# A hybrid decoder layer on one core: x tiles turned first, GLU between the first scores, one convolution tile on VectorE

## The chip, the core and the metric

The kernel runs on one core of a Trainium2 chip. The metric is the device time of one execution in microseconds (us), the median of several runs. The core has five engines with an instruction stream each: TensorE (PE in the rows; PEld is its weight load), VectorE (DVE), ScalarE (ACT), GpSimd (POOL) and SyncE (SP), which here issues nearly all DMA loads. Each engine works through its stream in order; streams meet at semaphores.

## What is computed

One step of a one-layer decoder for a prompt of 512 tokens and 8 sequences of 8 new tokens with 4096 cached positions each. Width 1024, 8 heads of 64, 512 convolution channels.

```python
h = _rmsnorm(x, g_pre_mix)
z = h @ w_in + b_in                    # q | k | v | cva | cvg
attn = moba_fn(q, k, v)                # per query: top 3 blocks of 256 keys + own block
glu = cva * jax.nn.sigmoid(cvg)
glu_ext = jnp.concatenate([cv_hist, glu], axis=1)
c = _causal_dwconv(glu_ext, w_cv_dw, b_cv_dw)        # 31 taps per channel
c = jax.nn.silu(_layernorm(c, g_cv_ln, b_cv_ln))
c = c @ w_cv_pw + b_cv_pw
x = x + _rmsnorm(jnp.concatenate([attn, c], axis=-1) @ w_out, g_post_mix)
u = _causal_dwconv(jnp.concatenate([ffn_hist, _rmsnorm(x, g_pre_ffn) @ w_up], axis=1), w_ffn_dw, b_ffn_dw)
gate, val = jnp.split(u, 2, axis=-1)
x = x + _rmsnorm((jax.nn.silu(gate) * val) @ w_down, g_post_ffn)
```

## The kernel before

There are 576 tokens: the prompt's 512 in four x tiles of 128, and the 64 sample tokens in a fifth, small tile that is handled first (`XO` is the order 4, 0, 1, 2, 3). Everything is in SBUF once; the paged cache (a batch here is one sequence, eight chunks of 512 positions, 1 MB of K and 1 MB of V each) is streamed through three K buffers and four V buffers.

All five streams are written out by hand, each as one program in a fixed order, so the order of the source is the order of the engine. **Front:** ScalarE sums the squares of an x tile (`x_square`), VectorE scales it (`x_scale`, L1298-1299), TensorE turns it (`x_tile`, L458), VectorE brings it home into `hT` (`x_home`, L1310). TensorE computes the sample tokens' query and key rows (L468), ScalarE copies them, TensorE turns them (L473), VectorE adds the biases (L1333, L1334), copies q out to 16 pieces of `qR` (L1340) and the own keys to `kOwn` (L1344); ScalarE spreads `qR` into `qS` (L946). A K chunk is turned by VectorE (`turn_k`, L1319), whose completion also frees its buffer for SyncE's next K load; there is room for four turned chunks, so a chunk of even number waits for scores that are done.

**A batch** b: `scores(b, j)` on TensorE (L511), j = 0 to 3, two chunks each; ScalarE copies them out as `S` (`put_scores`, L958); VectorE reduces them by block (L1369, L1370) and runs `softmax` (rank comparison L1382, penalty L1389, penalty adds on S L1403); ScalarE takes the exponentials (`exps`, L964); VectorE sums the rows (`row_sums`, L1411); TensorE turns the probabilities (L544), sums the denominators (L530, waits for the row sums) and multiplies by V in eight steps u (`weigh`, L565). VectorE normalizes (`norm_out`, L1416 and L1420), TensorE turns the result (L575). After each `weigh(b, u)` comes `fill(b, u)`, other work of the layer that every engine has its own list of; after steps 2 and 5 TensorE runs `scores(b+1, 0)` and `scores(b+1, 1)`. Before that in each step VectorE turns chunk u of the next batch.

**Other work between:** GLU projections by `glu_group` (L589), their sigmoid by `gate_exp` (ScalarE, L989), `gate` and `glu_values` (VectorE, L1424-1438). The convolution has 4 channel tiles of 31 taps, 124 taps in all: ScalarE makes each product (L1023, L1024) into one of two buffers `prod`, GpSimd adds it to `conv` (L1688, L1691) and so frees the buffer. ScalarE issues three products in a step of batches 0 to 3, four more behind the gates of batches 0 and 1, five around `put_tile` of batches 2 to 4, and what is left in batch 4, step 0. The prompt's attention runs as heads 0 to 3 in batch 4 and 4 to 7 in batch 5: VectorE's `p_stats` (L1452, L1455) gives the maxima, ScalarE the exponentials, VectorE's `p_sums` the reciprocal (L1462), GpSimd's `normalize` the probabilities `pP` (L1702), and TensorE turns them (L660). The convolution's statistics follow in batch 5. After the eight batches come the output projection, the up projection (645 to 975 us) and the down projection.

VectorE's part of a batch, the code that the change touches most:

```python
for u in range(SUPER):
    if b < NB - 1:
        turn_k(b + 1, u)
    if u == 0:
        row_sums(b)
    fill(b, u)
    if b < NB - 1 and u in (3, 6):
        reduce_scores(b + 1, u // 3 - 1)
norm_out(b)
```

## Time and profile before

| | |
|---|---|
| median of 3 runs | 1159.12 us (1158.74 to 1160.27) |
| the profiled execution | 1161.09 us, span 1159.3 us |
| TensorE busy | 976.0 us (84%) |
| VectorE busy | 661.5 us (57%) |
| GpSimd busy | 465.8 us (40%) |
| ScalarE busy | 446.2 us (38%) |
| mean granted clock of TensorE | 0.922 |
| DMA | 205.21 MB, mean 177 GB/s |

The shares are averages over stages with different limits. The page's line of the clock shows dips within the first half, and the DMA engines are busy there in most slices to nine tenths, against two or three tenths in the second half. Of the engines none is busy throughout in the first half, so the order and the waits between the engines matter there; the chain of waits and the engines' rows in order of time are the views to read.

### The profile page before, as it was taken

What the parts mean: (1) busy time and instruction counts of PE and PEld (TensorE: products, weight loads), DVE (VectorE), ACT (ScalarE), POOL (GpSimd) and SP (SyncE); (2) the same over time, 40 slices, a digit from 0 to 9 for tenths busy, and PEclk for the clock granted to TensorE, in tenths of its full rate; (3) what the DMA queues carried; (4) which work ended last, traced back from release to release, by engine and by line L of the source; (5) the groups of instructions that cost most, each with busy time, mean ns of one, the idle gap of its engine ahead of it and who ended that gap; (6) DMA issues with size and microseconds to landing.
All of it is one profiled execution on the core that took longest, in us unless ns stands there. A gap on an engine that the chain in (4) does not pass through costs nothing.

```text
span 1159.3 us, 19670 instructions
## 1 busy us (share of the span) xinstructions
PE 976.0 (84%) x7564; PEld 728.1 (63%) x7564; DVE 661.5 (57%) x915; ACT 446.2 (38%) x890; POOL 465.8 (40%) x413
## 2 busy tenths in 40 slices
PE   2498899787878796857979888999999995999995
PEld 1356665353544354535545558999999994777773
DVE  0759584636545467664461336888888886313214
ACT  1315665666576443424231213333333332134323
POOL 1002846748393522350000325456545652133443
PEclk9799899888889798987988898999999998899998
DMA  9679998979797774996934211322232221022232
GB/s 331 218 247 290 313 299 284 323 233 329 257 328 252 265 236 134 320 370 206 326 86 133 86 37 37 99 84 73 75 109 73 73 73 39 35 86 78 73 87 82
DMA packets 155208, 205.21 MB, mean 177 GB/s; under 512 B 10097, under 2 KB 75634, under 8 KB 155072
## 3 DMA queue, kind: packets, MB, share of 16 engines
q1 hardware_dynamic: 154619, 202.33, 52.8%
q10 hardware_dynamic: 495, 1.62, 0.5%
q8 instruction: 60, 0.98, 0.3%
q14 instruction: 34, 0.28, 0.1%
HBM read 198.59 MB, written 5.68 MB: 176 GB/s over the span
## 4 chain that ended last, share of the span: by engine, by line
PE 60%; DVE 14%; POOL 12%; ACT 8%; issue 3%; DMA 2%; POOLq 0%; SPq 0%; DVEq 0%; ACTq 0%
POOL conv L1691 10%; PE tp L839 6%; PE z L839 6%; PE sc L839 5%; PE z L880 5%; PE z L699 5%; PE ob L839 3%; PE sm L839 3%; PE sc L880 3%; PE tp L880 3%; PE z L589 3%; PE sc L511 2%; PE ob L565 2%; PE z L602 2%; DMA wk<-in_w_in 2%
## 5 line engine op out<-in xcount | busy, mean ns | idle before, releaser
L1691 POOL TENSOR_TENSOR conv<-conv,prod 128x576 f32<-128x576 f32 x120 | 170.4, 1420 | 106.2 <-ACT prod L1024 91.1
L1319 DVE STREAM_TRANSPOSE kT<-kN 128x2048 f32<-128x2048 f32 x64 | 145.4, 2296 | 27.8 <-PE sc L511 15.2
L1728 POOL TENSOR_TENSOR wulo<-wu,wuhi 128x2048 fp32r<-128x2048 f32 x22 | 102.5, 4659 | 23.9 <-ACT wuhi L1139 23.9
L1023 ACT ACTIVATE prod<-glu,consts 128x512 f32<-128x512 f32 x124 | 88.9, 717 | 47.8 <-POOL conv L1691 44.7
L1763 POOL TENSOR_TENSOR wdlo<-wd,wdhi 128x1024 fp32r<-128x1024 f32 x22 | 57.4, 2610 | 107.0 <-ACT wdhi L1256 107.0
L1634 DVE TENSOR_TENSOR cvo<-cvo,sg 128x576 f32<-128x576 f32 x22 | 89.3, 4059 | 0.0
L1612 DVE TENSOR_TENSOR fTlo<-fT,fThi 128x1152 fp32r<-128x1152 f32 x22 | 29.8, 1357 | 103.4 <-ACT fThi L1255 99.2
L565 PE MATMUL ob<-vN,pT 128*32 128x128 f32 x2048 | 75.1, 295 | 15.4 <-DMA vN<-in_cache_v 15.4
L602 PE MATMUL z<-hT,wz 128*128 128x512 f32 x192 | 87.7, 613 | 0.0
L565 PEld LDWEIGHTS ob<-vN,pT 128*32 128x32 f32 x2048 | 62.4, 142 | 30.4 <-DMA vN<-in_cache_v 16.8
L511 PE MATMUL sc<-kT,qS 128*32 128x256 f32 x1024 | 70.9, 424 | 5.4 <-DVE kT L1319 5.4
L1369 DVE TENSOR_REDUCE small<-S 128x8 f32<-128x512 f32 x32 | 21.6, 676 | 92.8 <-ACT S L958 92.6
L699 PE MATMUL z<-wo,hT 128*128 128x512 f32 (+1 forms) x160 | 72.0, 603 | 0.0
L1255 ACT ACTIVATE fThi<-fT 128x1152 fp32r<-128x1152 f32 x22 | 25.7, 1166 | 110.5 <-issue 110.5
L1627 DVE SCALAR_TENSOR_TENSOR cvo<-ux,small,cvo 128x512 f32<-128x512 f32 x88 | 66.2, 752 | 3.1
L1724 POOL TENSOR_TENSOR h2lo<-h2raw,h2hi 128x512 fp32r<-128x512 f32 (+1 forms) x10 | 11.9, 1212 | 139.2 <-ACT h2hi L1162 139.2
L589 PE MATMUL z<-hT,wz 128*128 128x288 f32 x256 | 66.8, 421 | 0.0
L602 PEld LDWEIGHTS z<-hT,wz 128*128 128x128 f32 x192 | 37.1, 197 | 45.1 <-issue 44.8
L544 PE MATMUL tp<-consts,S 128*128 128x128 f32 x128 | 24.8, 358 | 42.8 <-issue 24.8
L589 PEld LDWEIGHTS z<-hT,wz 128*128 128x128 f32 x256 | 49.7, 197 | 16.2 <-issue 2.4
L1757 POOL COPY last<-ux 128x2 f32<-128x2 f32 x44 | 9.9, 226 | 123.8 <-ACT ux L1233 123.8
L1702 POOL TENSOR_SCALAR pP<-pP,small 128x128 f32<-128x128 f32 (+3 forms) x32 | 34.2, 1085 | 54.0 <-DVE small L1462 54.0
(297 smaller groups left out, 2569.9 us busy)
## 6 DMA issues: line engine op xcount, KB each, us to landing
kN<-in_cache_k SPq DMA_DIRECT2D x256, 256.0 KB, 4.4
vN<-in_cache_v SPq DMA_DIRECT2D x256, 256.0 KB, 4.0
wu<-in_w_up SPq DMA_DIRECT2D x44, 512.0 KB, 4.6
wd<-in_w_down SPq DMA_DIRECT2D x22, 512.0 KB, 3.6
wz<-in_w_in SPq DMA_DIRECT2D x20, 512.0 KB, 6.4
wo<-in_w_out SPq DMA_DIRECT2D x1, 4096.0 KB, 14.1
wq<-in_w_in SPq DMA_DIRECT2D x1, 2048.0 KB, 15.1
wk<-in_w_in SPq DMA_DIRECT2D x1, 2048.0 KB, 19.8
```

Source lines behind the costliest of these rows:

```text
L511: ins = pe.matmul(bank[32 * h4:32 * h4 + 32, :].rearrange("p (a g k) -> p a g k", a=2, g=2)[:, :, g, :], qS[:, hc, :], kT[:, 2 * (j % 2):2 ...
L565: ins = pe.matmul(OB[32 * hp:32 * hp + 32, 0:P], w, vN[:, c % 4, i, hp * P:(hp + 1) * P], start=False, stop=(u == SUPER - 1 and i == 3))
L589: ins = pe.matmul(Z[half][:, 0:HALF], wz[:, i % 2, k, u, :], hT[:, k, half * HALF:(half + 1) * HALF], start=(k == 0), stop=(k == KC - 1))
L602: ins = pe.matmul(Z[x % 2][:, 0:TP_], wz[:, x // 2 % 2, k, x % 2, :], hT[:, k, 0:TP_], start=(k == 0), stop=(k == KC - 1))
L699: ins = pe.matmul(Z[nh][0:m, :], mixT[:, k, t * P:t * P + m], wo[:, k, nh * TP_:(nh + 1) * TP_], start=(k == 0), stop=(k == KC - 1))
L839: ins = pe.matmul(bank8[4 * (f % 2) + n][:, 0:HALF], w[:, k, u * P:(u + 1) * P], x[:, k, half * HALF:(half + 1) * HALF], start=(k == 0 and ...
L880: ins = pe.matmul(y_banks[nh][t][0:m, :], x[:, slot, k2, t * P:t * P + m], w[:, slot, k2, :], start=(first and k2 == 0 and j == 0), stop=( ...
L1023: act.activation(dst[:, 0:TP_], glu[:, i, j:j + TP_], ACT.Copy, scale=w_cv[:, i, j:j + 1])
L1319: dve.transpose(kT[:, u % 4, :, :].rearrange("p c (i k) -> p i c k", i=4), kN[:, c % 3, :, :].rearrange("p i (c k) -> p i c k", k=32)).the ...
L1634: me3.then(dve.tensor_tensor(cvo[:, f % 2, 0, :], cvo[:, f % 2, 0, :], sg2[:, f % 2, :], ALU.mult))
L1691: ins = pool.tensor_tensor(conv[:, i, :], conv[:, i, :], prod[:, n % 2, :], ALU.add).then_inc(s["prod_used"], 1)
L1728: pool.tensor_tensor(wulo[f % 2][:, :, :], wu[f % 2][:, :, :, :].rearrange("p k u n -> p k (u n)"), wuhi[f % 2][:, :, :].bitcast(F32), ALU ...
```

## The change

On SyncE the four x tiles are loaded ahead of the weights of q and k, and the first GLU weights ahead of K. On TensorE all five x tiles and the eight transposes of the convolution's history stand ahead of the query and key rows, the first GLU pair ahead of the first scores and the second pair between the first two. ScalarE takes the squares of all x tiles first and half of the copies into `qR`. VectorE has a new `taps`: the fourth convolution tile is multiplied and added there, two instructions a tap, one tap a step in batch 1 and one or two in batches 2 and 3; ScalarE's and GpSimd's taps are the other 93, and ScalarE's products are spread anew, two a step and more of them ahead of the exponentials. VectorE turns the next batch's K chunks one step ahead, chunks 0 and 1 in step 0, before the row sums. A semaphore `conv_last` says that VectorE's tile is done.

```diff
@@ SyncE
+            for t in range(4):
+                sp.dma_start(xA[:, t, :], a["x_prompt"][0, t * P:(t + 1) * P, :]).then_inc(s[f"x_loaded{t}"], 16)
             sp.dma_start(wq[:, :, :], w_in[:, :, 0:DA]).then_inc(s["wq_loaded"], 16)
             sp.dma_start(wk[:, :, :], w_in[:, :, DA:2 * DA]).then_inc(s["wk_loaded"], 16)
-            for t in range(4):
-                sp.dma_start(xA[:, t, :], a["x_prompt"][0, t * P:(t + 1) * P, :]).then_inc(s[f"x_loaded{t}"], 16)
...
+            load_wz(0)
             load_k(0)
             load_k(1)
+            load_k(2)
+            load_wz(1)
+            load_k(3)
             sp.dma_start(wv[:, :, :], w_in[:, :, 2 * DA:3 * DA]).then_inc(s["wv_loaded"], 16)
-            load_k(2)
-            load_wz(0)
-            load_k(3)
-            load_wz(1)
@@ TensorE
+            glu_group(0, 0)
+            glu_group(0, 1)
             pe.wait_ge(s["kown_put"], 1)
             scores(0, 0)
-            glu_group(0, 0)
-            glu_group(0, 1)
+            glu_group(0, 2)
+            glu_group(0, 3)
             scores(0, 1)
             sample_values()
-            glu_group(0, 2)
-            glu_group(0, 3)
@@ ScalarE
                 if b < 4:
-                    taps(3)
-                elif b == 4 and u == 0:
-                    taps(CT * CW)
+                    taps(2)
...
                 if b in (0, 1):
                     gate_exp(2 * b + 1, 0)
+                    taps(3)
                     gate_exp(2 * b + 1, 1)
                     taps(4)
                 if b in TILES_IN:
+                    taps(4)
+                    put_tile(TILES_IN[b][0])
                     taps(3)
-                    put_tile(TILES_IN[b][0])
-                    taps(2)
@@ VectorE
+            def taps(count):
...
+                for j in range(tap["n"], min(tap["n"] + count, CW)):
+                    w = w_cv[:, i, j:j + 1]
...
+                    dve.scalar_tensor_tensor(dst[:, 0:TP_], glu[:, i, j:j + TP_], w, dst[:, 0:TP_], ALU.mult, ALU.add)
+                    ins = dve.scalar_tensor_tensor(ds, gx[:, :, j:j + NT], w, ds, ALU.mult, ALU.add)
...
@@ VectorE, fill
+                if b == 1:
+                    taps(1)
+                elif b in (2, 3):
+                    taps(1 + u % 2)
@@ VectorE, a batch
                     if b < NB - 1:
-                        turn_k(b + 1, u)
+                        for ahead in ((0, 1) if u == 0 else (u + 1,) if u < 7 else ()):
+                            turn_k(b + 1, ahead)
                     if u == 0:
                         row_sums(b)
                     fill(b, u)
@@ GpSimd
-            for n in range(CT * CW):
+            for n in range((CT - 1) * CW):
```

ScalarE's stream behind the last scores of batch 0, before (`sig` is the gate's exponential, `prod` a tap's product, `S` the scores whose exponentials follow):

```order
L989 ACTIVATE sig<-z,small 128x288 [waits z1_done,z1_put] x2
L1023 ACTIVATE prod<-glu,consts 128x512 [waits hist_put,glu_clear,z1_put]
L1024 ACTIVATE prod<-glu,consts 128x64
L1023 ACTIVATE prod<-glu,consts 128x512
L1024 ACTIVATE prod<-glu,consts 128x64
L1023 ACTIVATE prod<-glu,consts 128x512 [waits prod_used]
L1024 ACTIVATE prod<-glu,consts 128x64
L1023 ACTIVATE prod<-glu,consts 128x512 [waits prod_used]
L1024 ACTIVATE prod<-glu,consts 128x64
L964 ACTIVATE S,small<-S,small 128x8x128 [waits nb_ready] x2
```

The same place of the changed kernel, where four more products stand between this piece and the exponentials of S:

```order
L987 ACTIVATE sig<-z,small 128x288 [waits z1_done,z1_put]
L1021 ACTIVATE prod<-glu,consts 128x512 [waits hist_put,glu_clear,z1_put]
L1022 ACTIVATE prod<-glu,consts 128x64
L1021 ACTIVATE prod<-glu,consts 128x512
L1022 ACTIVATE prod<-glu,consts 128x64
L1021 ACTIVATE prod<-glu,consts 128x512 [waits prod_used]
L1022 ACTIVATE prod<-glu,consts 128x64
L987 ACTIVATE sig<-z,small 128x288 [waits z1_done,z1_put]
L1021 ACTIVATE prod<-glu,consts 128x512 [waits prod_used]
L1022 ACTIVATE prod<-glu,consts 128x64
```

Three products now precede the second half of the gate, and seven in all precede the exponentials instead of four.

VectorE's stream at the start of batch 1's steps, before (`kT<-kN` is a turned K chunk, the `small` row with `probs_ready` the row sums):

```order
L1438 SCALAR_TENSOR_TENSOR glu<-z,consts,sig 128x8x8
L1319 STREAM_TRANSPOSE kT<-kN 128x4x16x32 [waits scores_done,kn_full1]
L1411 TENSOR_TENSOR small<-small 128x2 [waits den_done,probs_ready]
L1319 STREAM_TRANSPOSE kT<-kN 128x4x16x32 [waits kn_full2]
L1319 STREAM_TRANSPOSE kT<-kN 128x4x16x32 [waits scores_done,kn_full0]
```

And of the changed kernel, where `conv` is a tap of the fourth tile:

```order
L1435 SCALAR_TENSOR_TENSOR glu<-z,consts,sig 128x8x8
L1322 STREAM_TRANSPOSE kT<-kN 128x4x16x32 [waits scores_done,kn_full1]
L1322 STREAM_TRANSPOSE kT<-kN 128x4x16x32 [waits kn_full2]
L1408 TENSOR_TENSOR small<-small 128x2 [waits den_done,probs_ready]
L1526 TENSOR_SCALAR conv<-glu,consts 128x512 [waits hist_put,glu_clear,z1_put]
L1527 TENSOR_SCALAR conv<-glu,consts 128x64
L1322 STREAM_TRANSPOSE kT<-kN 128x4x16x32 [waits scores_done,kn_full0,dve_step]
L1529 SCALAR_TENSOR_TENSOR conv<-glu,consts,conv 128x512
L1530 SCALAR_TENSOR_TENSOR conv<-glu,consts,conv 128x64
```

A second chunk stands ahead of the row sums, and a tap behind every chunk.

VectorE's stream in batch 5, steps 5 and 6, before (the rows on `z` and `sm` are the statistics of the fourth prompt head, the RECIPROCAL starts its normalization):

```order
L1319 STREAM_TRANSPOSE kT<-kN 128x4x16x32 [waits kn_full2]
L1466 COPY hT<-sc 128x512 [waits pv2_done]
L1452 TENSOR_REDUCE small<-z 128x1 [waits ps_done]
L1455 TENSOR_SCALAR small<-small 128x1 [waits pexp,dve_step]
...
L1319 STREAM_TRANSPOSE kT<-kN 128x4x16x32 [waits scores_done,kn_full0]
L1462 RECIPROCAL small<-small 128x4 [waits pnorm,pexp]
```

And of the changed kernel:

```order
L1322 STREAM_TRANSPOSE kT<-kN 128x4x16x32 [waits scores_done,kn_full0]
L1463 COPY hT<-sc 128x512 [waits pv2_done]
L1449 TENSOR_REDUCE small<-z 128x1 [waits ps_done]
L1452 TENSOR_SCALAR small<-small 128x1 [waits pexp,dve_step]
...
L1322 STREAM_TRANSPOSE kT<-kN 128x4x16x32 [waits kn_full1]
L1459 RECIPROCAL small<-small 128x4 [waits pnorm,pexp]
```

The chunk that waits for scores stood behind the statistics and stands ahead of them now.

## Rows read from the trace of the kernel before

**Rows 1.** The page, costliest groups: line, engine, operation | busy, mean ns | idle, releaser.

```profile
L1691 POOL TENSOR_TENSOR conv<-conv,prod 128x576 f32<-128x576 f32 x120 | 170.4, 1420 | 106.2 <-ACT prod L1024 91.1
```

**Rows 2.** Busy by stretch: us, PE, PEld, DVE, ACT, POOL, clock, DMA share, GB/s.

```profile
105.00:165.00 60.00, 53.68 (x572) 40.02 (x571) 41.27 (x53) 38.42 (x82) 39.61 (x28) 0.91 0.90 297
...
645.00:975.00 330.00, 318.09 (x2233) 298.49 (x2233) 250.56 (x337) 100.85 (x199) 163.26 (x207) 0.98 0.23 68
```

**Rows 3.** The chain of waits, front: start us, us, what.

```profile
22.34 8.73 PE z L468 x32
...
55.14 2.48 PE sc L511 x32
57.62 9.05 PE z L589 x32
...
88.65 1.93 PE sc L511 x32
```

**Rows 4.** VectorE in order of time, front: start us, us, operation [idle before <-releaser].

```profile
12.48 0.22 DVE L1327 CAST mask<-consts 128x128 bf16<-128x128 f32 x1
...
34.79 1.29 DVE L1310 TENSOR_TENSOR hT<-sc,consts 128x512 f32<-128x512 f32 x2 [0.75 <-PE sc L458]
...
36.18 0.75 DVE L1299 TENSOR_SCALAR xA<-xA,small 128x1024 f32<-128x1024 f32 x1
...
37.63 4.76 DVE L1340 COPY qR<-qTs 32x256 f32<-32x256 f32 x16
```

**Rows 5.** Three lines of VectorE over the run: ns min/median/max, first and last start.

```profile
L1382 DVE TENSOR_TENSOR rank<-small x16: 413/424/1622, 94.1 to 594.7; 128x256 f32<-128x256 f32 x16
```

```profile
L1403 DVE TENSOR_TENSOR S<-S,small x32: 681/684/1898, 98.9 to 601.0; 128x512 f32<-128x512 f32 x32
```

```profile
L1424 DVE TENSOR_SCALAR sig<-sig x4: 460/1035/1660, 67.2 to 164.0; 128x576 f32<-128x576 f32 x4
```

**Rows 6.** GpSimd and VectorE in order of time, softmax of batches 0 and 1.

```profile
100.62 2.30 POOL L1688 TENSOR_SCALAR conv<-prod,consts 128x576 f32<-128x576 f32 x1 [69.31 <-ACT prod L1024]
...
160.42 3.71 DVE L1403 TENSOR_TENSOR S<-S,small 128x512 f32<-128x512 f32 x4
161.69 5.28 POOL L1691 TENSOR_TENSOR conv<-conv,prod 128x576 f32<-128x576 f32 x3 [8.60 <-ACT prod L1024]
```

**Rows 7.** The tile cvo of the up stage: ns min/median/max, first and last start.

```profile
L1627 DVE SCALAR_TENSOR_TENSOR cvo<-ux,small,cvo x88: 750/752/754, 703.9 to 973.4; 128x512 f32<-128x512 f32 x88
L1628 DVE SCALAR_TENSOR_TENSOR cvo<-ux,small,cvo x88: 276/279/4653, 704.6 to 974.1; 128x64 f32<-128x64 f32 x88
```

**Rows 8.** TensorE and VectorE in order of time, batches 0 and 1.

```profile
110.20 0.50 PE L530 MATMUL ob<-small,consts 128*128 128x1 f32 x4
173.01 0.98 PE L530 MATMUL ob<-small,consts 128*128 128x1 f32 x4 [1.68 <-DVE small L1411]
...
202.48 2.31 DVE L1319 STREAM_TRANSPOSE kT<-kN 128x2048 f32<-128x2048 f32 x1 [2.02 <-DMA kN<-in_cache_k]
208.70 0.69 DVE L1369 TENSOR_REDUCE small<-S 128x8 f32<-128x512 f32 x1 [3.91 <-ACT S L958]
212.25 0.13 DVE L1416 RECIPROCAL small<-ob 128x1 f32<-128x1 f32 x1
218.03 0.69 DVE L1369 TENSOR_REDUCE small<-S 128x8 f32<-128x512 f32 x1 [5.26 <-ACT S L958]
```

**Rows 9.** GpSimd, TensorE and VectorE in order of time, prompt heads in batches 4, 5.

```profile
382.14 7.62 POOL L1691 TENSOR_TENSOR conv<-conv,prod 128x576 f32<-128x576 f32 x5 [22.85 <-ACT prod L1024]
394.29 2.81 PE L660 MATMUL tp<-consts,pP 128*128 128x128 f32 x10 [8.31 <-POOL pP L1702]
485.79 0.29 DVE L1452 TENSOR_REDUCE small<-z 128x1 f32<-128x128 f32 x1 [0.76 <-PE z L651]
489.76 2.31 DVE L1319 STREAM_TRANSPOSE kT<-kN 128x2048 f32<-128x2048 f32 x1 [1.09 <-PE sc L511]
496.56 0.98 PE L660 MATMUL tp<-consts,pP 128*128 128x128 f32 x7 [0.68 <-POOL pP L1702]
```

More of the change, by code:

```diff
@@ L460, in x_tile @@
                     ins.then_inc(s["xt_done"], 1)
-            x_tile(0)
+            for i in range(TT):
+                x_tile(i)
+            pe.wait_ge(s["hist_loaded"], 32)
+            for r in range(2):
+                for c in range(CT):
+                    ins = pe.transpose((OB, SM)[r][:, c * 120:(c + 1) * 120], histN[0:120, r, c * P:(c + 1) * P],
+                                       ident[0:120, 0:120])
+                ins.then_inc(s["hist_done"], 1)
             pe.wait_ge(s["ht_ready"], 2)
@@ L1010, in taps @@
             def taps(count):
-                for n in range(tap["n"], min(tap["n"] + count, CT * CW)):
+                for n in range(tap["n"], min(tap["n"] + count, (CT - 1) * CW)):
                     i, j = n // CW, n % CW
@@ L1025, in taps @@
                                    scale=w_cv[:, i, j:j + 1]).then_inc(s["prod_put"], 1)
-                tap["n"] = min(tap["n"] + count, CT * CW)
+                tap["n"] = min(tap["n"] + count, (CT - 1) * CW)
             def put_rows():
@@ L1162, in h2_upper @@
                     act.activation(h2hi[:, 4 * j:4 * j + 4, t * P:t * P + tok(t)], raw, ACT.Copy).then_inc(s["h2_hi"], 1)
-            act.wait_ge(s["qr_ready"], 1)
+            put_states()
+            act.wait_ge(s["q_put"], 1)
+            qR5 = qR[:, :, :].rearrange("p (h x) t -> p h x t", x=4)
+            for g in (2, 3):
+                for x in range(4):
+                    ins = act.activation(qR5[32 * g:32 * g + 32, :, x, :], qTs[32 * x:32 * x + 32, :, :], ACT.Copy)
+            ins.then_inc(s["qr_ready"], 1)
+            act.wait_ge(s["qr_ready"], 2)
             spread_q(0)
-            put_states()
-            put_scores(0, 0)
             gate_exp(0, 0)
             gate_exp(0, 1)
+            put_scores(0, 0)
             put_scores(0, 1)
@@ L1327, in _ @@
             dve.tensor_copy(causal16, causal).then_inc(s["mask_put"], 1)
-            x_scale(1)
-            x_home(1)
-            x_scale(2)
+            for i in range(1, TT):
+                x_scale(i)
+                x_home(i)
             dve.wait_ge(s["qkt_done"], 1)
@@ L1337, in _ @@
             qR5 = qR[:, :, :].rearrange("p (h x) t -> p h x t", x=4)
-            for g in range(4):
+            for g in range(2):
                 for x in range(4):
@@ L1345, in _ @@
             ins.then_inc(s["kown_put"], 1)
-            x_home(2)
-            x_scale(3)
-            x_home(3)
-            x_scale(4)
             turn_k(0, 0)
-            x_home(4)
-            for u in range(1, 4):
-                turn_k(0, u)
+            turn_k(0, 1)
             def put_sample_values():
```

48 lines of the change are left out of this document (30 added, 18 removed).

## The prediction

> **What bounds the kernel now.** I read the busy time by stretch first. In the up projection TensorE works 318.09 of 330 us [rows 2]; the change touches nothing there or behind it, so what it is worth is decided in the first 645 us. In the stretch from 105 to 165 us, which stands for the eight batches, no engine is full: TensorE 53.68 of 60, VectorE 41.27, ScalarE 38.42, GpSimd 39.61, the DMA engines 0.90 of the time [rows 2]. There a wait counts only where TensorE, which runs in a fixed order, stands for it.
>
> The chain of waits shows the front: the query and key rows (8.73 us from 22.34), scores(0,0) at 55.14, a GLU pair of 9.05 us behind it, scores(0,3) at 88.65 [rows 3]. Between 31.07, where the rows end (22.34 + 8.73), and 55.14 TensorE waits mostly for VectorE: turned x tiles, 16 copies of q (4.76 us) [rows 4] and the turning of K chunks, 2.31 us each [rows 8].
>
> Then GpSimd, with 120 convolution adds of 1.420 us [rows 1]. They do harm in three ways. **First**, VectorE's operations that read two operands from SBUF grow when they meet a GpSimd add: the rank comparison takes 0.413 us alone and up to 1.622, the penalty add on S 0.681 and up to 1.898, the gate's add 0.460 and up to 1.660 [rows 5], 1.2 us more each, about the rest of one add. The place is seen at 160.42: four penalty adds take 3.71 us (3.7 less 4 x 0.68 is 1.0 too long) while GpSimd makes three adds from 161.69 [rows 6]; the gate's add behind them, the last of its line at 164.0, is the one of 1.660 or near it [rows 5]. In batch 0 GpSimd starts at 100.62 only [rows 6], when the softmax is almost through. **Second**, ScalarE's products wait for free buffers, so its copies of scores lag: VectorE waits 3.91 and 5.26 us for S at 208.70 and 218.03 [rows 8]. **Third**, in batch 4 five adds of 7.62 us stand ahead of the first prompt head's normalization, and TensorE waits 8.31 us for it [rows 9].
>
> **The change part by part.** All prices are relative to the profiled run (1161.09 us with a span of 1159.3; the median is 1159.12, 0.2% lower, and the sum is applied to the median).
>
> *Front.* VectorE is free at 12.70 (12.48 + 0.22). A tile needs 0.75 of scaling, a wait of 0.75 for its first half and 1.29 of bringing home [rows 4], with what lies between 3.0 us; with TensorE at half clock 3.7. Four tiles end at 24.7 to 27.5; the eight history transposes (estimated like the x tile's eight) add up to 1.8. The query and key rows start at some 28 instead of 22.34 and end at 36.7. Behind them only 10.5 us remain: 2.5 of copy, turn and bias, half the copies (2.4), the own-key copies (1.2) and two transposes (2 x 2.2). ScalarE's half of the copies runs beside these. scores(0,0) comes at 47 instead of 55.14; the first GLU pair now fits before it. From there to scores(0,3) it was 33.5 us; the pair of 9.05 is gone, which leaves about 24.4. So scores(0,3) starts at some 71.6 instead of 88.65: **-17.0**. Bounds: -7, if the K chunks or the x loop set the pace (eight of them must have landed by then), and -19, at full clock throughout.
>
> *Batch 0.* ScalarE gets three products between the two gate exponentials, so GpSimd starts some 4 us earlier and makes seven adds in one run, in the middle of the softmax. I count six operations that are blocked and weren't before (four penalty adds, the gate's add, one small one): 6 x 1.2 = 7.2. VectorE now turns two chunks ahead of the row sums, not one: +2.2. Those stood without slack, since TensorE's sum of the denominators starts at 110.20, right behind them [rows 8]. Less 0.4 that TensorE has left there: **+9.0** (0 to +11). *Batch 1* had three adds there and gets seven: 4 x 1.2 = 4.8, and +2.2, where TensorE waited 1.68 us for the row sums already [rows 8]: **+7.0** (0 to +9).
>
> *Batches 2 to 4.* Seven adds stand there instead of five in batches 2 and 3: two operations more each, 4 x 1.2: **+4.8**. By batch 4 one add is left, and the rank comparison gets its 2.4 back: **-2.4**.
>
> *Ends of batches 1 to 3.* VectorE's last stretch in batch 1 was chunk 6 (done at 204.8), reduction (held until 208.70 by S), chunk 7, normalization at 212.25 [rows 8]. With two products a step instead of three S is in time; now come a tap, chunk 7, a tap, the reduction (1.36), a tap. A tap has no row of its own; its form has one in the up stage, a multiply-add with both streams in SBUF: 0.752 for 512 columns and 0.279 for 64 [rows 7], 1.03 us. Unhindered the normalization comes 0.7 earlier in batch 1; batch 2 has five taps there and ends 1.3 later, batch 3 four and 0.3 later. With GpSimd at work 60% of the time (two adds of 1.5 us in a step of 5) each of the two instructions loses 0.6 x 0.7 on average, 0.85 per tap: +1.9, +5.7, +3.8. Behind it the reductions lose about 2.0 of their wait of 5.26 in each batch, because the copy of S that lagged is in time and only the last one still follows TensorE. Sum 11.4 - 6.0 = **+5.4**, between -5.1 (never blocked) and +16.5 (every GpSimd add of the last three steps blocks one instruction). I take the value between, since the row of this form fits neither end: 0.752 of 88 was never lengthened, yet its partner of 64 columns once took 4.653 [rows 7], though GpSimd was at work in half of that stage (163.26 of 330 us [rows 2]).
>
> The Trainium skill (page "SBUF — State Buffer", section "Who interferes with whom") says that a VectorE instruction with two SBUF inputs contends with a GpSimd instruction that reads SBUF, and speaks of an exclusive lock in which the later one waits out the whole instruction. The rows on rank and penalty agree (1.2 us more); the 0.752 us row does not show it. By the page alone the ends would stand nearer to +16.5 and the sum some 11 us higher; by the 0.752 us row alone at -5.1.
>
> *Prompt heads.* Batch 4: the five adds are gone, TensorE's wait of 8.31 shrinks to about 1.2: **-7.1** (0 to -8.3). But turning one chunk ahead moves chunk 6 from step 6 to step 5, ahead of the statistics of the fourth head. It waits for the scores that TensorE gives only at the end of step 5: the statistics began at 485.79, chunk 6 at 489.76 after a wait on them [rows 9]. Now the statistics start at 492.0 (489.76 + 2.31), take 2.9, and chunk 7 (2.2) stands ahead of the reciprocal that starts the normalization: 497.8 instead of 492.0. TensorE, which had 0.68 us of wait for it at 496.56 [rows 9], stands that much longer. Batches 4 and 5 alike: 2 x 5.8 = **+11.6** (0, if TensorE's order has work to catch up, to +13).
>
> *Without a price:* the halved copies and spreading on ScalarE (it waits there), the semaphore for the last tap (the tap ends in batch 3, its readers come in batch 5), the weights loaded before K (they are read first). Turning ahead frees K buffers earlier, worth at most a few us of V waits; bound 0 to -4, taken at 0.
>
> Sum: -17.0 + 9.0 + 7.0 + 4.8 - 2.4 + 5.4 - 7.1 + 11.6 = **+11.3**. 1159.1 + 11.3 = **1170.4 us**.
>
> **The rivals.** *A, the adds hardly meet the softmax.* If GpSimd's runs fall beside operations with one SBUF input (transposes, reductions), as the multiply-adds of 0.752 us did 88 times [rows 7], the blocking in batches 0 to 3 is gone. What is left: -17.0 + 4.4 (second transposes) - 2.4 - 5.1 - 7.1 + 11.6 = -15.6: **1143.5**, faster. The place is the softmax and the ends of batches 0 to 3, which hold 6.8 + 4.8 + 4.8 + 10.5 = 26.9 us of blocking in the sum; below 13 of these the kernel is faster. Against it: in batch 1 three adds already cost two operations a good microsecond each [rows 5, 6]. *B, half the blocking:* +11.3 - 13.4 = -2.1, **1157.0**. For it: VectorE and GpSimd may fall into step. *C, the front gives only 7 us*, because loads or x tiles set its pace, the rest as forecast: +11.3 + 10.0 = +21.3, **1180.4**. For it: the DMA engines are at 0.90 [rows 2]. With it I count the upper bound of the ends of batches 1 to 3 (every add blocks: +11.1, 1181.5).
>
> **How the numbers follow.** Forecast 0.53, with its own range 1162 to 1178; A 0.22; B 0.15; C 0.10. This measurement tells 0.2% from no change, 1156.8 to 1161.4. Faster: A, and half of B: 0.30. The same: the rest of B and the forecast's lower edge: 0.10. Slower: 0.60. The range for 8 in 10 is 1143 to 1182: it cuts A in half, and only the end of C lies outside.
>
> **What would show it.** Right: scores(0,3) near 72 us; penalty adds and the gate's add of batches 0 and 1 near 1.9 and 1.6 us; the sum of denominators of batch 0 some 8 us behind what the front's gain alone would give, at about 102 and not 93; a wait of TensorE of 5 to 6 us for the fourth head's normalization in batches 4 and 5; the wait of 8.31 gone. Wrong: taps near 1.0 us all through and a softmax that stays as long as before (A); scores(0,3) after 80 us (C); or the fourth head in time, which takes 11.6 us off the sum.

## The result and the profile after

The changed kernel takes 1172.74 us (median of 5 runs, 1170.12 to 1180.6) beside 1160.27 of the kernel before: a ratio of 1.011 with a 95% interval of 1.0066 to 1.0153, so it is slower by some 12 us. The forecast was +11.3 us. The profiled execution took 1170.12 us with a span of 1168.3, 9.0 more than the span before; it is the fastest of the five.

The page of the changed kernel, costliest groups (line, engine, operation | busy, mean ns | idle time before, what ended most of it), answers [rows 1]:

```profile
L1322 DVE STREAM_TRANSPOSE kT<-kN 128x2048 f32<-128x2048 f32 x64 | 146.3, 2300 | 92.9 <-PE sc L509 72.7
L1720 POOL TENSOR_TENSOR conv<-conv,prod 128x576 f32<-128x576 f32 x90 | 132.5, 1472 | 133.0 <-ACT prod L1022 122.4
```

The K chunks' row of the kernel before:

```profile
L1319 DVE STREAM_TRANSPOSE kT<-kN 128x2048 f32<-128x2048 f32 x64 | 145.4, 2296 | 27.8 <-PE sc L511 15.2
```

GpSimd's adds fell from 120 to 90, but one is 1.472 us long on average instead of 1.420. VectorE stands 92.9 us ahead of its K chunks, 72.7 of them for TensorE's scores (before it was 27.8 us and 15.2). That is the wait which turning ahead has put into its stream.

The chain of waits after, front (start us, us, what), answers [rows 3]:

```profile
28.18 7.04 PE z L476 x32
37.55 9.69 PE z L587 x32
47.24 1.86 PE sc L509 x32
...
71.12 2.67 PE sc L509 x32
```

The query and key rows start at 28.18 (predicted 28), scores(0,0) at 47.24 (47) and scores(0,3) at 71.12 (71.6), where it was 88.65. VectorE's last work ahead of scores(0,0), two K chunks, ends at 45.53 (41.03 + 4.50):

```profile
41.03 4.50 DVE L1322 STREAM_TRANSPOSE kT<-kN 128x2048 f32<-128x2048 f32 x2
```

So it is not VectorE that sets the start at 47.24 but TensorE's own GLU pair, which ends there (37.55 + 9.69).

The rest is read best as a running difference: the start of the same instruction after, less its start before, in the two traces. The rank comparison stands for the start of a softmax, the first multiplication with V in step 0 for the start of the fill steps.

| place | before, us | after less before |
|---|---|---|
| rank, batch 0 | 94.1 | -16.8 |
| step 0, batch 0 | 111.5 | -12.8 |
| rank, batch 1 | 155.6 | -15.0 |
| step 0, batch 1 | 174.4 | -8.2 |
| rank, batch 2 | 221.6 | -7.6 |
| step 0 / step 1, batch 2 | 240.7 / 250.4 | -5.0 / -6.5 |
| rank, batch 3 | 287.2 | -2.9 |
| step 0 / step 1, batch 3 | 305.7 / 315.3 | -0.4 / -2.0 |
| rank, batch 4 | 352.5 | -0.2 |
| step 0, batch 4 | 374.8 | -2.4 |
| step 3, batch 4 (behind the first head) | 399.1 | -9.1 |
| rank, batch 5 | 436.7 | -0.2 |
| step 0, batch 5 | 453.8 | +0.2 |
| rank, batch 6 | 514.8 | +10.0 |
| step 0, batch 7 | 616.6 | +9.6 |

The front's gain is there and is gone again by batch 4; the two batches with the prompt heads then make the loss.

The four penalty adds of batch 0 in the kernel before:

```profile
98.91 2.49 DVE L1403 TENSOR_TENSOR S<-S,small 128x512 f32<-128x512 f32 x4
```

In the softmax of batches 0 and 1 the changed kernel's VectorE, GpSimd and TensorE show, in order of time (start us, us, operation [idle before <-releaser]), against [rows 6] and [rows 8]:

```profile
82.08 4.91 DVE L1400 TENSOR_TENSOR S<-S,small 128x512 f32<-128x512 f32 x4
82.73 10.21 POOL L1720 TENSOR_TENSOR conv<-conv,prod 128x576 f32<-128x576 f32 x6
86.91 1.66 DVE L1421 TENSOR_SCALAR sig<-sig 128x576 f32<-128x576 f32 x1
97.97 0.61 PE L528 MATMUL ob<-small,consts 128*128 128x1 f32 x4 [2.27 <-DVE small L1408]
...
143.11 11.88 POOL L1720 TENSOR_TENSOR conv<-conv,prod 128x576 f32<-128x576 f32 x7 [12.01 <-ACT prod L1022]
147.59 6.13 DVE L1400 TENSOR_TENSOR S<-S,small 128x512 f32<-128x512 f32 x4
153.64 1.67 DVE L1421 TENSOR_SCALAR sig<-sig 128x576 f32<-128x576 f32 x1
164.80 0.98 PE L528 MATMUL ob<-small,consts 128*128 128x1 f32 x4 [7.18 <-DVE small L1408]
```

Four penalty adds take 4.91 and 6.13 us instead of 2.49 and 3.71, the gate's add 1.66 and 1.67 (0.46 undisturbed), and in batch 1 TensorE's wait for the row sums is 7.18 us instead of 1.68.

In the prompt heads' batches, against [rows 9]:

```profile
384.71 0.98 PE L658 MATMUL tp<-consts,pP 128*128 128x128 f32 x7 [1.98 <-POOL pP L1731]
...
410.50 2.31 DVE L1322 STREAM_TRANSPOSE kT<-kN 128x2048 f32<-128x2048 f32 x1 [9.07 <-PE sc L509]
413.31 0.27 DVE L1449 TENSOR_REDUCE small<-z 128x1 f32<-128x128 f32 x1
414.52 0.37 ACT L1051 ACTIVATE pP<-z,small 128x128 f32<-128x128 f32 x1 [14.26 <-DVE small L1452]
418.13 0.90 PE L658 MATMUL tp<-consts,pP 128*128 128x128 f32 x3 [5.98 <-ACT pPT L1064]
...
500.06 0.90 PE L658 MATMUL tp<-consts,pP 128*128 128x128 f32 x3 [5.99 <-ACT pPT L1064]
```

TensorE's wait for the first head fell from 8.31 to 1.98. Chunk 6 waits 9.07 us for the scores with the fourth head's statistics behind it; ScalarE waits 14.26 us for these; and TensorE waits 6.0 us, in both batches alike, for a copy (pPT) that stands on ScalarE behind the fourth head's exponentials.

TensorE's granted clock fell there too. Each row has the stretch in us and its length, the busy times of PE, PEld, DVE, ACT and POOL, then PEclk (1.00 is 2.4 GHz, 0.50 is 1.2 GHz), DMA share and GB/s; first before, then after:

```profile
398.00:442.00 44.00, 37.81 (x415) 21.93 (x407) 26.67 (x44) 14.50 (x35) 12.81 (x10) 1.00 0.67 226
470.00:513.00 43.00, 37.54 (x411) 21.79 (x403) 25.34 (x38) 17.34 (x37) 18.88 (x13) 1.00 0.94 343
```

```profile
406.80:410.00 3.20, 3.20 (x33) 1.58 (x36) 0.00 (x0) 0.00 (x0) 0.00 (x0) 0.50 0.43 161
417.00:423.70 6.70, 5.57 (x39) 2.85 (x40) 2.18 (x4) 2.00 (x5) 4.27 (x4) 0.50 0.18 57
488.70:491.90 3.20, 3.20 (x33) 1.54 (x36) 0.00 (x0) 0.00 (x0) 0.00 (x0) 0.50 0.57 214
499.00:505.60 6.60, 5.54 (x39) 2.85 (x40) 2.11 (x4) 1.93 (x5) 5.56 (x5) 0.50 0.14 44
```

The kernel before ran these steps of both batches at the full clock. In the changed kernel each batch has two stretches at half clock: one during the scores at the end of step 5, with TensorE busy ahead of it, and one that begins while TensorE stands for pPT and covers what follows. Step by step the running difference grows, in batch 4 and batch 5 alike, by 1.64 us at the first, by 5.75 in the wait, and by 1.5 behind it, at the second.

### The profile page after: what moved, and what is told of

It is laid out like the page before. It is cut to its first block, busy times and chain, and to the rows that moved or that the text cites. A ratio compares the mean times of both kernels' runs of the same rounds, so it can differ in the third digit from the quotient of the medians.

```text
span 1168.3 us, 19625 instructions
## 1 busy us (share of the span) xinstructions
PE 987.9 (85%) x7564; PEld 732.2 (63%) x7564; DVE 719.1 (62%) x969; ACT 421.4 (36%) x836; POOL 426.2 (36%) x382
## 4 chain that ended last, share of the span: by engine, by line
PE 64%; DVE 17%; ACT 6%; issue 5%; SPq 3%; DMA 2%; POOL 1%; POOLq 0%; DVEq 0%; ACTq 0%
PE tp L838 6%; PE z L838 5%; PE sc L838 5%; PE z L879 5%; PE z L697 5%; PE sc L509 4%; PE z L600 3%; PE ob L838 3%; PE sm L838 3%; PE sc L879 3%; PE tp L879 3%; PE ob L563 3%; SPq L315 2%; PE z L587 2%; DVE kT L1322 2%
## 5 line engine op out<-in xcount | busy, mean ns | idle before, releaser
L1322 DVE STREAM_TRANSPOSE kT<-kN 128x2048 f32<-128x2048 f32 x64 | 146.3, 2300 | 92.9 <-PE sc L509 72.7
L1720 POOL TENSOR_TENSOR conv<-conv,prod 128x576 f32<-128x576 f32 x90 | 132.5, 1472 | 133.0 <-ACT prod L1022 122.4
L1663 DVE TENSOR_TENSOR cvo<-cvo,sg 128x576 f32<-128x576 f32 x22 | 93.7, 4260 | 0.0
L509 PE MATMUL sc<-kT,qS 128*32 128x256 f32 x1024 | 79.8, 465 | 3.3 <-DVE kT L1322 3.3
L1021 ACT ACTIVATE prod<-glu,consts 128x512 f32<-128x512 f32 x93 | 66.4, 714 | 31.1 <-POOL conv L1720 29.4
L1258 ACT ACTIVATE fThi<-fT 128x1152 fp32r<-128x1152 f32 x22 | 25.7, 1166 | 110.2 <-issue 110.2
L956 ACT ACTIVATE S<-sc 128x512 f32<-128x512 f32 x32 | 35.6, 1114 | 77.4 <-PE sc L509 77.4
L509 PEld LDWEIGHTS sc<-kT,qS 128*32 128x32 f32 x1024 | 36.3, 131 | 35.8 <-issue 20.6
## 6 DMA issues: line engine op xcount, KB each, us to landing
wo<-in_w_out SPq DMA_DIRECT2D x1, 4096.0 KB, 14.2
xA<-in_x_prompt SPq DMA_DIRECT2D x4, 512.0 KB, 11.7
```

What stands on the lines that cost most here:

```text
L509: ins = pe.matmul(bank[32 * h4:32 * h4 + 32, :].rearrange("p (a g k) -> p a g k", a=2, g=2)[:, :, g, :], qS[:, hc, :], kT[:, 2 * (j % 2):2 ...
L1021: act.activation(dst[:, 0:TP_], glu[:, i, j:j + TP_], ACT.Copy, scale=w_cv[:, i, j:j + 1])
L1322: dve.transpose(kT[:, u % 4, :, :].rearrange("p c (i k) -> p i c k", i=4), kN[:, c % 3, :, :].rearrange("p i (c k) -> p i c k", k=32)).the ...
L1663: me3.then(dve.tensor_tensor(cvo[:, f % 2, 0, :], cvo[:, f % 2, 0, :], sg2[:, f % 2, :], ALU.mult))
L1720: ins = pool.tensor_tensor(conv[:, i, :], conv[:, i, :], prod[:, n % 2, :], ALU.add).then_inc(s["prod_used"], 1)
```

## The experiments

Each group of runs has its own runs of the kernel before, whose medians lie between 1158.2 and 1161.6 us. So kernels of different groups are compared by how far each stands from its own kernel before: the changed kernel is 12.5 us above it, and "against before" in what follows means this. Where a place is named, the difference is between the starts in the profiles, and each kernel has one.

**The prompt heads.** In batches 4 and 5 the chunks are turned in their own step again:

```diff
-for ahead in ((0, 1) if u == 0 else (u + 1,) if u < 7 else ()):
+for ahead in (u,) if b in HEADS_AT else ((0, 1) if u == 0 else (u + 1,) if u < 7 else ()):
```

> The changed kernel, but in batches 4 and 5, which hold the prompt heads, VectorE turns chunk u of the next batch in step u as before, and the row sums follow the first chunk. My theory: the chunk that waits for scores ahead of the fourth head's statistics costs 9 us in batch 4 and 9.8 in batch 5 (running difference to the kernel before: -9.1 at step 3 of batch 4, -0.2 at the next softmax, +0.2 at the first step of batch 5, +10.0 at the next softmax). So both are gone: about 18 us less than the changed kernel, 1172.7 - 18 = 1154 to 1156. Rival: the heads wait for ScalarE's exponentials whatever the order of the chunks: not more than 4 us less, 1168 or later, and TensorE's wait of 6.0 us for pPT in both batches stays.

Measured 1158.38 us (ratio to before 1.0002, 0.9988 to 1.0016), 0.1 us above before, so 12.3 less than the changed kernel; the theory had the cause and expected some 6 us too much of it. TensorE's waits in batches 4 and 5 (engine, line, waited for: us in total, times, longest us), first of the changed kernel, then of this one:

```profile
PE tp L658 <- ACT pPT L1064: 14.4, 8, 6.0
...
PE tp L658 <- POOL pP L1731: 4.0, 2, 2.1
```

```profile
PE tp L658 <- POOL pP L1731: 5.3, 4, 2.0
PE tp L658 <- ACT pPT L1064: 3.2, 8, 0.4
```

The waits of 6.0 us are gone. From step 3 of batch 4 to the first step of batch 7 the running difference now moves from -5.2 to -0.7, 4.5 us, where the changed kernel lost 18.7, so 14.2 us are gone. They are the two waits (5.75 each) and the loss at half clock behind each (1.5). The stretch at half clock during the scores of batch 4 is still there (410.6 to 414.0, 1.6 us), so that part does not come from the order of the chunks. In the kernel without GpSimd's adds, below, the same places lose 17.5 us, so the adds are not the cause either. In this profile batch 0 cost 7.7 us and not 4.0: its penalty adds took 6.15 us. In the four other profiles below with the same softmax of batch 0 they took 6.12 or 6.13; the changed kernel's own profile (4.91) was a light one.

**One chunk of it.** Which chunk? The next kernel turns all chunks ahead as changed, but in these batches chunk 6, with 7 behind it, in step 6:

```diff
-for ahead in ((0, 1) if u == 0 else (u + 1,) if u < 7 else ()):
+for ahead in ((0, 1) if u == 0 else () if b in HEADS_AT and u == 5 else (6, 7) if b in HEADS_AT and u == 6 else (u + 1,) if u < 7 else ()):
```

> The changed kernel, but in batches 4 and 5 chunk 6 alone, with chunk 7 behind it, is turned in step 6 and not in step 5, so that the fourth head's statistics don't stand behind it; the other chunks are turned ahead as changed. My theory: of the 18 us between the changed kernel and the one with nothing ahead in these batches (1158.4) this one chunk makes 14 to 16: 1157 to 1161, and TensorE's waits of 6.0 us for pPT are gone. Rival: chunk 4, turned in step 3 ahead of the second head's reciprocal after a wait of 5.5 us, costs as much: 1164 to 1168.

Measured 1167.72 us (1.0052, 1.0034 to 1.007): my theory missed, and the number is in the rival's range. The waits of 6.0 for pPT are gone (0.42 is the longest), but TensorE waits 2.85 and 2.86 us for the fourth head's normalization instead, ahead of which VectorE now turns two chunks and not one:

```profile
423.13 0.98 PE L658 MATMUL tp<-consts,pP 128*128 128x128 f32 x7 [2.85 <-POOL pP L1731]
...
501.44 0.98 PE L658 MATMUL tp<-consts,pP 128*128 128x128 f32 x7 [2.86 <-POOL pP L1731]
```

The edit put a second chunk ahead of the reciprocal, so it does not separate chunk 6 cleanly. What is shown: the wait for pPT hangs on chunk 6; moving it gives back about half of what the kernel above gave (6.4 of 12.3 us against before, 7.0 of 14.2 in the profiles). Of the 11.7 us that these batches still lose in the profile, 4.4 are the two new waits (2.85 each where it was 0.67 and 0.68 before). Most of the rest falls in places where the clock is at half and was not before (400.7 to 404.2, 424.6 to 428.0 and others). The rival's mechanism, chunk 4 ahead of the second head, is not shown by this.

**No chunk ahead at all.**

```diff
-for ahead in ((0, 1) if u == 0 else (u + 1,) if u < 7 else ()):
-    turn_k(b + 1, ahead)
+turn_k(b + 1, u)
```

> The changed kernel with no K chunk turned ahead in any batch (chunk u in step u, one chunk ahead of the row sums), everything else as changed. My theory: besides the 18 us of the prompt heads, the second transpose of 2.2 us ahead of the row sums is gone where TensorE waits for them, in batches 0, 1, 2 and 3, 4 to 8 us more: 1146 to 1151. Rival: turning ahead frees K buffers a step earlier, so without it the K loads come later and the ends of batches 1 to 3 wait longer: 1154 or more, no better than with the prompt heads' batches alone.

Measured 1146.01 us (0.9902, 0.9871 to 0.9933): another 12 us than with the heads' batches alone. The second transpose costs in batch 1, where TensorE's wait for the row sums falls from 7.18 to 5.0, and the end of batch 1 gains 1.3 instead of losing 0.5. Beside that kernel's profile, batches 0 to 3 take 6.1 us less between rank and step 0, where the row sums stand, and 8.1 less from there to the next rank, in the fill steps and ends. The rival falls: if K loads come later, it costs less than this gains.

**The front alone,** with 124 taps on ScalarE and GpSimd and no chunk ahead; the diff is the front's part of the one shown ahead of the prediction.

> The kernel before with the front alone (x tiles loaded and turned first, GLU around the first scores, ScalarE's half of the copies); all 124 taps on ScalarE and GpSimd and the K chunks turned in their step. My theory: the first softmax starts 16.8 us earlier and keeps that, since nothing of it is turned into a wait: 1160 - 17 = 1141 to 1146. Rival: the loads can't follow; K and V chunks are waited for in batches 0 to 2 and give back 6 to 12 us: 1149 to 1156.

Measured 1141.91 us (0.9859, 0.9835 to 0.9883). The running difference is -16.6 at the first step of batch 0, of batch 4 and of batch 6 alike. So the front's gain is neither eaten by loads nor by anything else. Against before this kernel gains 16.3 us, so the rest of the change costs 28.8 (25.7 in the profiles).

**The adds left out.** GpSimd makes no add after the first tap of a tile:

```diff
-ins = pool.tensor_tensor(conv[:, i, :], conv[:, i, :], prod[:, n % 2, :], ALU.add).then_inc(s["prod_used"], 1)
+pool.sem_inc(s["prod_used"], 1)
```

> The changed kernel with GpSimd's 90 convolution adds left out (the first tap of each of the three tiles is still written, the other products are made and dropped), so nothing of GpSimd stands beside VectorE in batches 0 to 3. My theory: the adds are what lengthens VectorE. The four penalty adds take 2.5 us in every batch, the gate's add 0.46, the rank pair 0.76, every tap 0.75 and 0.28 (now up to 1.985 and 1.428), and the batches come 4 + 5 + 3.4 + 3.4 us earlier for the softmax and 3 to 8 us for the ends: about 1148 to 1156. Rival: the long times come from something else, such as waits on VectorE's own results or the DMA's writes: some penalty adds stay at 1.9 us and some taps over 1.2.

Measured 1149.16 us in one run. VectorE's taps, the changed kernel's two lines first, then this kernel's (ns min/median/max, first and last start):

```profile
L1529 DVE SCALAR_TENSOR_TENSOR conv<-glu,consts,conv x30: 708/751/1985, 167.6 to 343.1; 128x512 f32<-128x512 f32 x30
```

```profile
L1530 DVE SCALAR_TENSOR_TENSOR conv<-glu,consts,conv x30: 272/280/1428, 168.2 to 343.7; 128x64 f32<-128x64 f32 x30
```

```profile
L1529 DVE SCALAR_TENSOR_TENSOR conv<-glu,consts,conv x30: 708/711/760, 160.6 to 320.7; 128x512 f32<-128x512 f32 x30
L1530 DVE SCALAR_TENSOR_TENSOR conv<-glu,consts,conv x30: 276/280/297, 161.2 to 321.4; 128x64 f32<-128x64 f32 x30
```

And the softmax of batch 0:

```profile
81.42 2.49 DVE L1400 TENSOR_TENSOR S<-S,small 128x512 f32<-128x512 f32 x4
83.82 0.45 DVE L1421 TENSOR_SCALAR sig<-sig 128x576 f32<-128x576 f32 x1
```

No tap is longer than 0.760 and 0.297 us, no gate's add than 0.460, no penalty add than 0.709. What lengthens VectorE is GpSimd's add, and an add of some 1.4 us costs a blocked instruction 1.2 us whatever its own size. Up to the rank of batch 4 this kernel stands at -22.7, the changed one at -0.2: the blocking is worth 22.5 us there (the products' lag on ScalarE in it), beside the 26.9 that the prediction counted.

**The products behind the exponentials.** The seven products are issued behind the exponentials and the turned probabilities:

```diff
 gate_exp(2 * b + 1, 0)
-taps(3)
 gate_exp(2 * b + 1, 1)
-taps(4)
...
 spread_q(b + 1)
+if b < 5:
+    taps(7)
```

> The changed kernel, but ScalarE's seven products of batches 0 to 4 that stand ahead of the exponentials stand behind them, so that GpSimd has nothing to add while VectorE is in the softmax. My theory: VectorE's operations with two SBUF operands are no longer blocked there; four penalty adds take 2.5 us instead of 4.9 and 6.1 in batches 0 and 1, the gate's add 0.46 instead of 1.66, the rank steps of batches 2 and 3 1.5 instead of 4.9: about 4, 5, 3.4 and 3.4 us, of which the fills take some back, 10 to 15 us less than the changed kernel: 1158 to 1163. Rival: the blocking only moves, since the seven adds now meet VectorE's taps and ScalarE's copies of scores in the fill steps: within 4 us of the changed kernel, 1169 to 1176.

Measured 1159.62 us (1.0011, 0.9991 to 1.0031), 11 less than the changed kernel against before: the theory. With the chunks not turned ahead, however:

> The changed kernel with both: no chunk turned ahead, and the seven products behind the exponentials. My theory: the two costs stand one behind the other on TensorE's path and add up, so of 1146.0 the softmax gives back some 11 to 13 us more: 1132 to 1136. Rival: they share the same cover (what the row sums no longer wait for, the ends of the batches wait for): 1140 to 1144.

Measured 1151.51 us (0.9911, 0.9877 to 0.9945). That is 10.1 us less than before, where the kernel with the products ahead of the exponentials had 12.2: no gain, and the two intervals cover each other. Neither theory had that. Nothing is blocked in the softmax (2.5 us of penalty adds in every batch), but TensorE's waits for the normalization in batches 0 to 3 grew; first the kernel with no chunk ahead and the products ahead of the exponentials, then this one:

```profile
PE tp L573 <- DVE oN L1417: 16.5, 3, 9.3
```

```profile
PE tp L573 <- DVE oN L1415: 40.8, 4, 14.2
```

The adds that left the softmax come later in the fill steps, and there they meet VectorE's taps. The same with all 124 taps on GpSimd, the front alone:

> The front alone (all 124 taps on ScalarE and GpSimd, no chunk ahead), with the four or five products of batches 0 to 4 behind the exponentials. My theory: the adds in the softmax cost the kernel before too, 2.4 us in batch 1 and about 3 us each in batches 2, 3 and 4: 1141.9 - 8 to 11 = 1131 to 1134. Rival: GpSimd, which has 31 adds more here, starts later and has not caught up by batch 4, where TensorE already waits 8.3 us for it: 1140 or more.

Measured 1147.97 us (0.9873, 0.983 to 0.9916): the rival. Against before it gains 13.7 us and the front alone 16.3, which the intervals do not separate; the 8 to 11 us that the theory expected are not there. In the profile the two kernels stand alike until step 1 of batch 4 (-17.0 and -16.6), where ten adds are left instead of five and this one loses 4.1 us. The ends of batches 0 to 3 wait 27.9 us in all for the normalization instead of 9.5.

**The taps in the middle.** In the kernel with no chunk ahead and the products behind, VectorE's 31 taps stand in steps 1 to 4 of the three batches:

```diff
-if b == 1:
-    taps(1)
-elif b in (2, 3):
-    taps(1 + u % 2)
+if b in (1, 2, 3) and 1 <= u <= 4:
+    taps(2 if b == 1 else 3)
```

> As the kernel with no chunk ahead and the products behind the exponentials, but VectorE's taps stand in steps 1 to 4 of batches 1 to 3 (two or three a step) instead of in every step, so none is near the normalization. My theory: the taps cost only at the ends of the batches (about 1.5 to 3.5 us each in batches 2 and 3 after the change, running difference), where TensorE waits for the normalization: 3 to 7 us less than that kernel. Rival: in the middle they delay chunks 4 and 5, for which TensorE's next scores wait: the same or up to 4 us more.

Measured 1134.76 us (0.9772, 0.9724 to 0.9819): 17 us less than the kernel with no chunk ahead and the products behind, more than expected. The wait for the normalization falls from 40.8 to 11.2 us, and 17.2 us of waits for chunks take part of its place:

```profile
PE sc L509 <- DVE kT L1320: 17.2, 4, 4.9
PE tp L573 <- DVE oN L1415: 11.2, 4, 3.4
```

With the products ahead of the exponentials, as the change has them:

> The changed kernel with no chunk turned ahead and VectorE's taps in steps 1 to 4 of batches 1 to 3, the seven products where the change has them, ahead of the exponentials. It tells which of its two edits makes the kernel with both (1134.8) faster than the one with no chunk ahead alone (1146.0). My theory: both are needed. The taps in the middle clear the ends of batches (about 1, 5 and 4 us lost in batches 1 to 3), but the softmax of batches 0 to 3 stays blocked by 10 to 14 us: 1140 to 1146. Rival: the place of the taps is all: 1133 to 1137, and the place of the products is worth nothing.

Measured 1137.67 us (0.9756, 0.97 to 0.9812), four runs with one far below the others (1126.30). The two intervals cover each other: with the taps in the middle the place of the products is worth nothing that these runs can tell, although the profiles differ by 6 us. The rival holds, within 0.7 us of its range. And the taps in the middle with the chunks turned ahead, one edit of the changed kernel:

> The changed kernel with one edit: VectorE's taps stand in steps 1 to 4 of batches 1 to 3 (two or three a step) and not in every step. It measures the term for the ends of batches 1 to 3, +5.4 in the prediction, by itself. My theory: the taps between chunk 6 and the normalization are that term, so 5 to 8 us less than the changed kernel, 1165 to 1168 beside 1172.7. Rival: with the chunks turned ahead the ends wait for S and for K loads anyway: within 2 us of the changed kernel, 1171 or more.

Measured 1170.95 us (1.0082, 1.0059 to 1.0104), within 2 us of the changed kernel (2.3 against before): the rival's number. So without turning ahead the place of the taps is worth 17 us with the products behind and some 12 with them ahead (24.0 us below before instead of 12.2), and with turning ahead nothing that these runs can tell. VectorE's stream in batch 2 shows where the two differ; first the changed kernel with the taps in the middle:

```profile
251.38 2.31 DVE L1322 STREAM_TRANSPOSE kT<-kN 128x2048 f32<-128x2048 f32 x1 [4.20 <-PE sc L509]
253.62 0.75 DVE L1529 SCALAR_TENSOR_TENSOR conv<-glu,consts,conv 128x512 f32<-128x512 f32 x1
254.29 1.42 DVE L1530 SCALAR_TENSOR_TENSOR conv<-glu,consts,conv 128x64 f32<-128x64 f32 x1
255.75 1.98 DVE L1529 SCALAR_TENSOR_TENSOR conv<-glu,consts,conv 128x512 f32<-128x512 f32 x1
257.65 1.42 DVE L1530 SCALAR_TENSOR_TENSOR conv<-glu,consts,conv 128x64 f32<-128x64 f32 x1
...
279.65 0.48 PE L573 MATMUL tp<-consts,oN 128*128 128x128 f32 x1 [9.18 <-DVE oN L1417]
```

Then with no chunk ahead (products ahead of the exponentials in both):

```profile
239.14 0.71 DVE L1529 SCALAR_TENSOR_TENSOR conv<-glu,consts,conv 128x512 f32<-128x512 f32 x1
239.77 0.28 DVE L1530 SCALAR_TENSOR_TENSOR conv<-glu,consts,conv 128x64 f32<-128x64 f32 x1
240.08 1.90 DVE L1529 SCALAR_TENSOR_TENSOR conv<-glu,consts,conv 128x512 f32<-128x512 f32 x1
241.90 1.44 DVE L1530 SCALAR_TENSOR_TENSOR conv<-glu,consts,conv 128x64 f32<-128x64 f32 x1
...
248.08 2.31 DVE L1322 STREAM_TRANSPOSE kT<-kN 128x2048 f32<-128x2048 f32 x1
...
265.46 0.47 PE L573 MATMUL tp<-consts,oN 128*128 128x128 f32 x1 [4.20 <-DVE oN L1417]
```

Turned ahead, chunk 4 stands at step 3 and waits 4.20 us for TensorE's next scores (6.56 in the changed kernel), with the taps of that step behind it. The taps themselves are hardly dearer for it: in both kernels GpSimd makes 11.3 us of adds without a pause (from 249.22 and from 240.02), and a tap that meets them takes 3.3 to 3.4 us instead of 1.0. What differs is the wait: without turning ahead the taps of step 3 use that time, and the chunk behind them finds its scores done. TensorE waits 9.18 us for the normalization at the end of the batch in the one, 4.20 in the other. That the 4.20 us of waiting make this difference is argued from the order and not tested by itself.

**Everything but the front,** that is the kernel of 1134.76 us with the front of before:

> The kernel before with what the fastest kernel so far has besides the front: VectorE's tile in steps 1 to 4 of batches 1 to 3, the seven products behind the exponentials, no chunk ahead; the front as before. My theory: the front (-16.6) and the rest are independent, and the rest is worth 27.0 - 16.6 = 10 us of the 27.0 by which the first step of batch 7 came earlier there: 1160 - 10 = 1148 to 1152. Rival: the rest gains only when the front has made room, or the other way round: 1157 or more, or 1144 and less.

Measured 1152.44 us (0.9927, 0.9895 to 0.9958), 8 us less than before, at the upper edge of the theory; its running difference at the first step of batch 7 is -9.0. With the front's -16.6 that makes -25.6, against the -27.0 of the kernel with both: they add up.

## Why the prediction was right, point by point

The direction and the parts held. That the sum came within 1.2 us (+12.5 beside +11.3) is in part luck: the heads cost 7.1 us more than priced, and gains that the prediction did not foresee take 5.3 off.

- **Front, -17.0:** -16.8 in the trace, and the three starts are within 0.5 us. That it is kept is shown by the front alone. The path to scores(0,0) was another, and its time came out by luck: the rows end at 35.2 and not at 36.7, VectorE's work behind them takes 10.3 us (priced 10.5) and would have let the scores start at 45.5, but the GLU pair, which was said to fit before them, holds TensorE until 47.24.
- **Batch 0, +9.0:** 4.0 in the profiled run, 7.7 to 8.3 in the three profiles of kernels with the same code in that batch (the heads' kernel, the one with chunk 6 back, the one with the taps in the middle and the chunks ahead), whose penalty adds took 6.12 to 6.15 us. The term was a little high, and the profiled run met fewer adds; that can be part of the difference between its +9.0 and the +12.5 of the medians. The sum of denominators, said to start at about 102 and not at 93, starts at 97.97 in the profiled run, at 100.25 to 101.56 in those three and at 93.72 with the front alone.
- **What is blocked:** the prediction speaks of operations that read two operands from SBUF and counts the gate's add among them. That one reads one tile and a constant, and grew all the same (0.46 to 1.66 us). The count was right, the condition too narrow.
- **Batch 1, +7.0:** 6.8 (from -15.0 to -8.2).
- **Softmax of batches 2 and 3, +2.4 each, and of batch 4, -2.4:** 2.6, 2.5 and -2.2.
- **Ends of batches 1 to 3, +5.4:** 0.5 + 3.6 + 1.8 = 5.9. The size is right and the working behind it is not. A tap was taken at 1.03 us and 0.85 of blocking; in GpSimd's run it costs up to 3.4, elsewhere 1.0. And the prediction saw no wait there, while chunk 4 waits for scores ahead of step 3's taps. Moving the taps away from the ends gave 2.3 us against before, within the noise, so the term is not the number of taps between chunk 6 and the normalization, as the prediction put it; without turning ahead the same move gave 12 and 17 us, so it is the two changes together.
- **First head, -7.1:** -6.7 (from -2.4 to -9.1).
- **Fourth head, +5.8 in each of two batches:** the mis-sized term. Between step 3 of batch 4 and the rank of batch 5 the trace loses 8.9, and in batch 5 9.8, 18.7 in all instead of 11.6. The cause holds (with the chunks back in their step 12.3 us are gone against before, and 14.2 of the 18.7 in the trace), but not the place: TensorE stands 6.0 us for the third head's copy on ScalarE, which follows the fourth head's exponentials, and not for the fourth head's normalization, for which it does not wait at all. The 5.8 fits the 5.75 of that wait by luck: it is reckoned for another wait, and its own working (statistics at 492.0, 2.9 of them, a chunk of 2.2) ends at 497.1 and not at 497.8, which makes 5.1. What the term leaves out is TensorE's clock, which the prediction reckons with in the front alone: in each batch 1.6 and 1.5 us are lost where the granted clock is at half and was full before, 6.3 of the 7.1 us by which the term is short. Why the clock falls during the scores is open; this is read from one profile of each kernel.
- **Not foreseen:** 2.2 us gained in the fill steps of batch 0, and 1.5 and 1.6 between steps 0 and 1 of batches 2 and 3. There the granted clock was 0.83 in both batches before and is 0.98 and 1.00 after; the front alone shows the first of them too (1.5), so they are clock and not work that the change has saved. They make up for most of what the heads cost beyond the forecast: -16.8 + 4.0 + 6.8 + 5.1 - 2.2 + 5.9 - 6.7 + 18.7 = 14.8, less these 5.3 is 9.5, beside 9.6 at the first step of batch 7 (the rest is rounding and smaller shifts).
- **The rivals:** A and B fall with the penalty adds and the kernel without adds (22.5 us of blocking up to batch 4, where A has none and B 13.4), C with scores(0,3) at 71.12.
- **The rule of the Trainium skill** (page "SBUF — State Buffer", section "Who interferes with whom") on two SBUF inputs holds for the taps as well: 1.985 and 1.428 us beside GpSimd's adds, 0.760 and 0.297 at most without them. The 0.752 us row [rows 7] was no counter-example: none of those 88 multiply-adds starts while a GpSimd add runs, though 43 run beside one of its small copies. The one of 64 columns that took 4.653 us starts at 745.17, behind an add of 4.62 us that starts at 745.12. A few lines further in the same loop the blocking stood on the page of before, on average 4.059 us for a product of two SBUF tiles that takes 0.75 undisturbed:

```profile
L1634 DVE TENSOR_TENSOR cvo<-cvo,sg 128x576 f32<-128x576 f32 x22 | 89.3, 4059 | 0.0
```

So the rows of before already spoke for blocking, against the lower bound of the ends of batches.

## What to carry to other kernels

An engine that is asked to work ahead takes its waits ahead too: before an instruction is moved up, look for what it waits for and for what stands behind it, here statistics and taps that had nothing to do with the chunk. Work given to VectorE to relieve GpSimd is cheap only where GpSimd does not work; with no chunk turned ahead, 31 taps at the same total cost 12 to 17 us more or less by the steps in which they stood. A wait of TensorE can cost more than its length: here 6.0 us of standing were followed by 1.5 us lost at half clock, so read the granted clock behind a wait before pricing it. And parts of a change that are good by themselves should be tried by themselves: the front alone is 1.4% faster than the kernel before, the front with VectorE's tile in the middle of the batches, the products behind the exponentials and no chunk ahead 2.3% (1134.76 us), and the change that holds both is 1.1% slower.
